# One add over four PSUM banks for both output tiles of a down block

### Which function is being tuned?

```python
x = x + concat(rms_norm(att), rms_norm(lru)) @ w_out
hf = rms_norm(x) @ w_up                 # 2048 -> 8192
x = x + square(relu(hf)) @ w_down       # 8192 -> 2048
y = rms_norm(x)
```

### Which lines change?

The two calls of `add_rows` for a down block become one call of `add_pair`: it waits until both tiles of the block are counted, adds 128 x 1040 elements over the block's four banks, and counts 2 in `d_out`. The add of tile 0 of a chunk's last block, which stood ahead of `sum_2` in the last down block, moves with that of tile 1 to the start of the next chunk's `up_pair`. The last chunk's adds, outside the loop, stay single.

```diff
--- before.py
+++ after.py
@@ -1675,7 +1675,7 @@
                 if j:
                     last_quarter(c, j - 1)
                 else:
-                    add_rows(c - 1, DOWNS - 1, 1)
+                    add_pair(c - 1, DOWNS - 1)
                 ring_lo(c, g + 2)
                 if j:
                     quarter_lo(c, j - 1, 2)
@@ -1715,6 +1715,13 @@
                 rows = A[:, 2 * d + m, :].rearrange("p (a t) -> p a t", a=2)
                 V.tensor_tensor(rows, rows, pair_view(pair), ALU.add).then_inc(d_out[pair // 2], 1)
 
+            def add_pair(c, d):
+
+                b0 = 4 if d % 2 == 0 else 0
+                dve.wait_ge(down_done, KD * c + 2 * d + 2)
+                rows = A[:, 2 * d:2 * d + 2, :].rearrange("p m (a t) -> p (m a) t", a=2)
+                V.tensor_tensor(rows, rows, PS[:, b0:b0 + 4, 0:HT], ALU.add).then_inc(d_out[b0 // 4], 2)
+
             def down(c, first=False):
                 if not first:
                     last_quarter(c, 1)
@@ -1722,8 +1729,7 @@
                     quarter_lo(c, 1, 3)
                 for d in range(DOWNS):
                     if d:
-                        add_rows(c, d - 1, 0)
-                        add_rows(c, d - 1, 1)
+                        add_pair(c, d - 1)
                     if d < DOWNS - 1:
                         ring_lo(c, UPS + d + 1)
                     if first and d < 4:
@@ -1738,7 +1744,6 @@
                     if d == DOWNS - 1:
                         ring_lo(c + 1, 1)
                     if d == DOWNS - 1:
-                        add_rows(c, d, 0)
                         sum_2(c + 1, 0)
 
             def gain(k):
```

### What did one profiled run look like?

The page is one execution under the profiler, slowest core; times in us unless marked ns, Lnnn a source line. Parts: engine busy times, 40 slices in busy tenths (PEclk is TensorE's granted clock), DMA queues, the critical chain, the costliest instruction groups (busy, mean ns, idle before and its releaser), DMA issues.

```text
span 2346.5 us, 50023 instructions
## 1 busy us (share of the span) xinstructions
PE 2269.5 (97%) x19872; PEld 2202.1 (94%) x19872; DVE 1605.5 (68%) x2042; ACT 856.8 (37%) x1200; POOL 156.4 (7%) x195
## 2 busy tenths in 40 slices
PE   7999999999999999999999999999999999999996
PEld 6998888888988999999999999999999999999996
DVE  7349889988884598676666666666666566566563
ACT  5133433344344233243343243243243243243245
POOL 0001111111114031000000000000000000000002
PEclk8999999999999999999999999999999999999998
DMA  7357999999975342333433333333333342343332
GB/s 243 95 148 244 320 328 316 322 302 331 312 277 186 102 130 69 100 108 99 117 107 98 116 107 98 116 110 95 116 118 88 116 125 81 115 125 86 111 108 91
DMA packets 386828, 368.47 MB, mean 157 GB/s; under 512 B 12243, under 2 KB 350580, under 8 KB 385572
## 3 DMA queue, kind: packets, MB, share of 16 engines
q1 hardware_dynamic: 359684, 295.38, 40.9%
q0 software_dynamic: 18608, 67.64, 8.1%
q10 hardware_dynamic: 8448, 4.20, 0.6%
HBM read 354.22 MB, written 12.94 MB: 156 GB/s over the span
## 4 chain that ended last, share of the span: by engine, by line
PE 61%; DVE 17%; issue 8%; DMA 5%; ACT 5%; DVEq 3%; SPq 1%; POOL 0%; ACTq 0%; POOLq 0%
PE PS L1854 32%; PE PS L1858 16%; DVE KR L1320 4%; PE PS L2280 3%; PE PS L2282 3%; PE PS L2281 3%; ACT WH L1071 3%; DMA VR<-in_cache_v 2%; DMA RAW<-in_w_up 2%; DVE WL L1613 2%; DVE SC L1322 2%; DVE RAW L1641 1%; DVE WL L1188 1%; DVE RAW L1647 1%; PE PS L1997 1%
## 5 line engine op out<-in xcount | busy, mean ns | idle before, releaser
L1071 ACT ACTIVATE WH<-RAW 128x1024 fp32r<-128x1024 f32 x338 | 351.1, 1056 | 789.5 <-PE PS L1858 521.5
L1613 DVE TENSOR_TENSOR WL<-RAW,WH 128x1024 fp32r<-128x1024 f32 x338 | 413.3, 1223 | 137.3 <-ACT WH L1071 136.3
L1854 PE MATMUL PS<-XH,WH 128*128 128x260 f32 x1952 | 411.2, 292 | 20.1 <-DVE XL L1253 5.8
L1854 PE MATMUL PS<-HH,WH 128*128 128x260 f32 x2048 | 412.3, 282 | 3.1 <-DVE HL L1618 3.1
L1858 PE MATMUL PS<-HH,WL 128*128 128x260 f32 x2048 | 411.6, 282 | 0.0
L1854 PE MATMUL PS<-HL,WH 128*128 128x260 f32 x2048 | 410.8, 282 | 0.0
L1854 PE MATMUL PS<-XL,WH 128*128 128x260 f32 x1952 | 396.4, 285 | 0.0
L1858 PE MATMUL PS<-XH,WL 128*128 128x260 f32 x1952 | 395.9, 285 | 0.0
L1716 DVE TENSOR_TENSOR A<-A,PS 128x520 f32<-128x520 f32 x256 | 177.2, 695 | 266.2 <-PE PS L1858 265.6
L1854 PEld LDWEIGHTS PS<-XH,WH 128*128 128x128 f32 x1952 | 304.4, 191 | 38.3 <-issue 23.1
L1854 PEld LDWEIGHTS PS<-HH,WH 128*128 128x128 f32 x2048 | 314.6, 188 | 3.4 <-issue 2.7
(11 more groups left out here) (328 smaller groups left out, 2982.9 us busy)
## 6 DMA issues: line engine op xcount, KB each, us to landing
RAW<-in_w_up SPq DMA_DIRECT2D x158, 512.0 KB, 4.2
KR<-in_cache_k POOLq DMA_DIRECT2D x128, 512.0 KB, 5.4
VR<-in_cache_v SPq DMA_DIRECT2D x128, 512.0 KB, 6.7
RAW<-in_w_down SPq DMA_DIRECT2D x128, 512.0 KB, 4.5
RAW<-in_w_in SPq DMA_DIRECT2D x82, 512.0 KB, 5.4
RAW<-in_w_out SPq DMA_DIRECT2D x32, 512.0 KB, 4.9
xT_spill<-A SPq DMA_DIRECT2D x1, 4160.0 KB, 16.2
VR<-xT_spill SPq DMA_DIRECT2D x16, 260.0 KB, 3.4
```

Source lines behind the costliest of these rows:

```text
L1071: nc.scalar.activation(RING_H[SLOT[i]], RB[b], ACT.Copy).then_inc(f_hi, 1)
L1613: V.tensor_tensor(RING_L[SLOT[i]], RB[op_block(i)], RING_H[SLOT[i]].bitcast(F32), ALU.subtract).then_inc(f_lo, 1)
L1854: mm(dsts[c], wh(k), x[:, k, c * HT:(c + 1) * HT], start=first and n == 0 and x is xh, stop=False)
```

### What were the times without the change?

| | |
|---|---|
| time, median of 3 runs | 2346.17 us (2345.36 to 2349.21) |
| the profiled execution's own time | 2348.13 us |
| its span | 2346.5 us |
| TensorE busy | 2269.5 us (97%) |
| VectorE busy | 1605.5 us (68%) |
| ScalarE busy | 856.8 us (37%) |
| stretch 1655.00 to 1701.56 us (a down stage) | TensorE busy 46.56 of 46.56 us, VectorE 24.85 us |
| stretch 1701.56 to 1742.00 us (the up stage behind it) | TensorE busy 39.84 of 40.44 us, VectorE 31.14 us |

### Faster or slower?

The kernel became slower: 2372.72 us median (2369.55 to 2375.18, 4 runs) against 2347.69 us (2345.36 to 2349.94, 4 runs) for the kernel before beside it, ratio 1.01 with a 95% interval of 1.0084 to 1.0116. That is 25.0 us.

A forecast was written before the change was run, and what follows sets the result against it. The prediction took TensorE to bound the feed-forward half, so VectorE's 18 us saving counted nothing; 15 stalls of 1.68 us gave 25.2 us, with little absorbed, for 2370.5 us, range 2365 to 2375.

The forecast's parts named there:

- TensorE is the bound, so VectorE's saving is worth nothing: Feed-forward half: TensorE busy in 97% of the span; VectorE saves about 0.15 us a pair, 18 us in all, off the path.
- Late adds inside the down stage are free: Within a down stage: the next block uses the other four banks; the weight split is due only about 5.7 us later.
- The stall, forecast at 1.68 us a boundary: Chunk boundary: the next chunk's first weight load waits for the merged add, at 1703.12 instead of 1701.44.
- Little would be absorbed: Up stage after the boundary: TensorE paces the next splits; at most some tenths of a microsecond of the stall may vanish.
- The sum: All 15 chunk boundaries: 15 x 1.68 = 25.2 us lost, forecast time 2370.5 us.

### Why was the prediction right?

The cause of the 25.0 us is that TensorE stands still at each of the 15 chunk boundaries. The first product of the next chunk writes bank 0; before, tile 0 of the last down block had been added, and its banks freed, while tile 1 was still multiplied. The merged add starts only when both tiles are done, takes 1.238 us, and frees all four banks at its end. With only the last block of each chunk merged the kernel took 2373.95 us, ratio 1.0112 (1.0089 to 1.0135), the full loss; with the 105 other merged adds in place and the last block added tile by tile it took 2351.54 us beside 2349.82 for the kernel before, ratio 1.0003 (0.9991 to 1.0015).

Point by point:

- **TensorE is the bound, so VectorE's saving is worth nothing.** Forecast: 18 us off the path. VectorE's busy time fell by 1605.5 - 1586.0 = 19.5 us in the changed kernel, and by 16.7 us in the one with the last block added tile by tile again, which was no faster than before. A pair costs 1.238 us in place of 2 x 0.695, so 0.152 us is saved by having one instruction less, 18.2 us in 120 pairs. The Trainium skill (Perfetto Trace Analysis, "Optimizing Scalar/DVE Operations") gives VectorE an overhead of about 125 ns for each operation on PSUM and says that grouping can help throughput if the engine is saturated; the trace's 152 ns is somewhat more, and at 67% busy the condition is not met.
- **Late adds inside the down stage are free.** Right: with merged adds in the first seven blocks and the last block added tile by tile, a down stage took 45.90 us, as before, since the next block writes the other four banks.
- **The stall, forecast at 1.68 us a boundary.** From weight load to weight load it is 1.67 us: in the changed kernel the last pair of down matmuls starts at 1711.97 us, the first up product's load would have come 0.12 us later, at 1712.09, and came at 1713.76. The add's duration was forecast at 1.24 us and measured 1.238; the estimate was read off two different operations, an add with a PSUM operand (520 columns) and a weight split without one (1024 columns), and no run had shown that both scale alike. Two small terms were off and cancelled, which was luck: the load restarted 0.05 us after the add's recorded end (1712.47 + 1.24 = 1713.71), not 0.12, and the add began 0.50 us after the start of that pair, not 0.44. The restart took 0.05 us at 13 of the 15 boundaries and 0.12 at the first and the last; what decides between the two is not shown.
- **Little would be absorbed.** The forecast allowed some tenths of a microsecond. Nothing vanished: the up stage took 41.66 us on average, 41.57 before, and TensorE's waits for weight splits were 11.6 us, 11.0 before. ScalarE's first copy there kept its place behind the last down matmuls (0.52 us after their start, 0.53 before), so it gained on TensorE; but the next copy is released by TensorE's own product and came late together with it, 3.28 us behind the first up weight load as before.
- **The sum.** 15 x 1.68 = 25.2 us was forecast, 25.0 measured; by the windows a chunk cost 1.66 us more, 24.9 us in 15. The forecast time, 2370.5 us, lies 2.2 us below the measured median: it was counted from 2346.17 us, while the kernel before measured 2347.69 beside the change (1.5 us), and it stands 0.9 us below its own sum, 2346.17 + 25.2 = 2371.4, for an absorption that did not come.

What the prediction did not split, a run did. With two single adds at the boundary that both wait for both tiles, and no merged add anywhere, the kernel took 2365.16 us, ratio 1.007 (1.0048 to 1.0091): the stall follows the operation that frees the bank, 0.695 us with a gap of 1.05 us, 1.238 us with a gap of 1.56 us. About 1 us of each stall is the lateness of a narrow add, about 0.5 us the width.

### What carries over to other kernels?

Before two operations are merged, look at who waits for the first of them alone: the merged one starts with the later input and releases at its own end, for every consumer. Seven of the eight merged adds of a chunk were free, since the other half of the buffers was in use; the eighth, whose banks the next stage's first product needs at once, cost 1.66 us a chunk. Here TensorE, the bound, waited for a few large operations of an engine that was 67% busy, and smaller operations with earlier counts were the better exchange, even at more busy time. The Trainium skill (Perfetto Trace Analysis, "Optimizing Scalar/DVE Operations") says that where VectorE is not saturated but causes bubbles on other engines, breaking up instructions may let work finish sooner; the runs here agree: 19.5 us of VectorE time were gained by merging and 25.0 us of the kernel lost.

### What was not expected of the hardware?

One small thing in how a stall is recorded. The first matmul after the stall at a chunk boundary of the changed kernel starts 0.01 us behind its weight load (1713.76 and 1713.77 us) and shows 0.39, where a matmul in the stream starts 0.12 us behind its load and shows 0.28; the second follows at 1713.99, 0.22 us later, where the stream has 0.12. So the gap read from matmul to matmul, 1.56 us, is 0.1 us short of the loss; the gap between weight loads, 1.67 us, or the period of a chunk, 1.66 us longer, gives it. The idle time that the profile lists, 1.40 us, is shorter still, because the recorded 0.28 us of the last matmul reaches past the 0.12 us at which the next would have started.
